# First stage of a gated hybrid layer: raw slots, order of the mod tiles, and work between units

## The edit

The first stage has eight raw slots instead of four, three of the new ones in the room of `hL` (k-tiles 9 and up) and one behind `xT`; later stages keep four. Its loops are written out. Tiles of scale and shift alternate (4, 0, 5, 1, 6, 2, 7, 3), and their rows are gathered in two PSUM banks by turns. The turn of a tile stands after the third unit of the next one. Parameters, x transposes, bias rows, squares and roots stand between units; ScalarE, not VectorE, copies the transposes of x out of PSUM. h is made for four k-tiles as soon as their scale and shift are there: k-tiles 0 to 7 during tiles 5 and 6 of the stage (counted from 0), 8 to 15 after the last unit. VectorE scales with `coef` and the root in one instruction, and the shift is added in the copy to `hH` and in the subtraction to `hL`. The diff is cut; the old blocks are in the kernel above.

```diff
@@ -45,8 +45,9 @@
 COL_P, COL_B, COL_C, COL_H, COL_G = 3 * AW, 3 * AW + PW, 3 * AW + PW + CC, 3 * AW + PW + 2 * CC, 3 * AW + PW + 3 * CC
 PR, SA = slice(0, TP), slice(TP, T)
 RAW = 4
+EARLY_RAW = 8
 SPLIT = (2, 4)
-ADA_PARTS = (0, 2, 4, 6, 8)
+ADA_ORDER = (4, 0, 5, 1, 6, 2, 7, 3, 8)
 UNIT = 8 * P
 
 
@@ -127,18 +128,19 @@
 
     def __init__(self, base, per, it, l):
         self.n = it * per + (base + l)
-        self.raw = (base + l) % RAW
+        self.early = base < U_QKV
+        self.raw = l % EARLY_RAW if self.early else (base + l) % RAW
 
         first = base == U_M and isinstance(it, int) and l < 18
         self.ring = SPLIT[(base < U_QKV or base >= U_M) and not first]
         self.spl = (base + l) % self.ring
-        self.turn = it * (per // RAW) + (base + l) // RAW
-    raw_free = property(lambda s: s.n + 1)
+        self.turn = it + l // EARLY_RAW if self.early else it * (per // RAW) + (base + l) // RAW - (N_ADA * 8 // RAW - N_ADA)
+    raw_free = property(lambda s: s.n + (1 if s.early else 1 + EARLY_RAW - RAW))
     arrived = property(lambda s: s.turn * 16 + 16)
     spl_free = property(lambda s: s.n + 3 - s.ring)
     hi_done = property(lambda s: s.n + 1)
-    lo_done = property(lambda s: s.n + 5)
+    lo_done = property(lambda s: s.n + EARLY_RAW + 1)
     used = property(lambda s: s.n + 3)
 
 
@@ -185,7 +187,8 @@
     hH = place("hH", [P, KD, T], F32R)
     hL = place("hL", [P, KD, T], F32R)
     L0 = at["top"]
-    (xN, xs, cc, sqj), e = region(H0, ("xN", [P, NB, D], F32), ("xs", [NS, D], F32), ("cc", [9, D], F32), ("sqj", [P, D], F32))
+    (xN, xs, cc, gap, *early), e = region(H0, ("xN", [P, NB, D], F32), ("xs", [NS, D], F32), ("cc", [9, D], F32), ("gap", [P, UNIT], F32),
+                                          *[(f"raw{i}", [P, UNIT], F32) for i in range(RAW, EARLY_RAW - 1)])
     assert e <= L0
     (rowsB, rows1, rowsF, rowsC, rowsP), _ = region(
         L0, ("rowsB", [64, P], F32), ("rows1", [80, P], F32), ("rowsF", [88, 3, P], F32), ("rowsC", [16, CC], F32),
@@ -194,6 +197,10 @@
         L0, ("xr", [P, KD, T], F32), ("rb", [P, T], F32),
         ("relb", [33, 12], F32), ("onehot_s", [33, G, BW], F32), ("brows", [HG, G, BW], F32),
         ("ssq", [P, 5], F32), ("rs", [P, 5], F32), ("diag", [P, 5, P], F32), ("xT", [P, KD, T], F32))
+    early.append(place("raw7", [P, UNIT], off=end0))
+    assert end0 + UNIT * 4 <= (nc.sbuf_usable_end - 4 * UNIT * 4) // 32 * 32
+    raws = [raw[:, i, :] for i in range(RAW)] + early
+    sqj = xr[:, KD // 2:, :].rearrange("p k t -> p (k t)")[:, 0:D]
     csig = sqj[0:9, :]
 
     (ns, vn, qk, stage, qB), e1 = region(
...
@@ -330,7 +337,7 @@
             sp.dma_start(dst, src).then_inc(w_raw[u.raw], 16)
 
         def slab(u, w, k0, col, k=8, width=P, off=0, free=False):
-            dst = raw[:, u.raw, off * P:(off + k * width // P) * P].rearrange("p (k n) -> p k n", n=width)
+            dst = raws[u.raw][:, off * P:(off + k * width // P) * P].rearrange("p (k n) -> p k n", n=width)
             load(u, dst, w[:, k0:k0 + k, bass.ds(col, width)], free)
 
         def ada_unit(u, tile, j):
@@ -339,9 +346,9 @@
         sp.dma_start(ident, a["ident"]).then_inc(c_in, 16)
         sp.dma_start(cc[0:1, :], a["c_prompt"]).then_inc(c_in, 16)
         sp.dma_start(cc[1:9, :], a["c_sample"]).then_inc(c_in, 16)
-        with sp.Fori(0, 8) as it:
+        for n in range(N_ADA):
             for l in range(8):
-                ada_unit(Unit(U_ADA, 8, it, l), it, l)
+                ada_unit(Unit(U_ADA, 8, n, l), ADA_ORDER[n], l)
         with sp.Fori(0, 9) as it:
             for l in range(4):
                 slab(Unit(U_QKV, 4, it, l), w_in, 8 * (l % 2), it * 256 + l // 2 * P)
...
@@ -427,13 +434,12 @@
         gp.wait_ge(set_up, 1)
         gp.dma_start(relb[0:32, :], a["rel_bias"]).then_inc(bias_in, 16)
         gp.dma_start(onehot, a["onehot"]).then_inc(bias_in, 16)
-        next_bias_rows(0, 1)
         for b in range(NB):
             gp.dma_start(xN[:, b, :], a["x_prompt"][0, b * P:(b + 1) * P, :]).then_inc(x_in, 16)
         gp.dma_start(xs, a["x_sample"].rearrange("b t n -> (b t) n")).then_inc(x_in, 16)
         gp.dma_start(heads_mask, a["heads"]).then_inc(k_in, 16)
         gp.dma_start(counts, a["counts"]).then_inc(k_in, 16)
-        next_bias_rows(1, 7)
+        next_bias_rows(0, 7)
         gp.wait_ge(mod_tr, 9)
         gp.wait_ge(b_out, 6)
         gp.dma_start(d_bias, brows).then_inc(bias_st, 16)
...
@@ -578,44 +584,75 @@
         for l in range(2):
             hi(Unit(0, 0, 0, l), start=True)
 
-        def tiles(part):
...
+        def squares(b):
+            nc.scalar.activation(sqj, xN[:, b, :], ACT.Square, accum_out=ssq[:, b:b + 1]).then_inc(ssq_done, 1)
+            act.wait_ge(ssq_done, b + 1)
+        def sample_squares():
+            nc.scalar.activation(sqj[0:NS, :], xs, ACT.Square, accum_out=ssq[0:NS, 4:5]).then_inc(ssq_done, 1)
+        def x_copy(n):
+            act.wait_ge(x_tr, n + 1)
+            if n < 16:
+                b, q = n // 4, n % 4
+                nc.scalar.copy(xT[:, 4 * q:4 * q + 4, b * P:(b + 1) * P], X_BANK[n % 4].rearrange("p (k t) -> p k t", t=P)).then_inc(x_out, 1)
+            else:
+                nc.scalar.copy(xT[:, :, SA], Y[:, 1, 0:KD * NS].rearrange("p (k t) -> p k t", t=NS)).then_inc(x_out, 1)
+        def x_roots():
+            act.wait_ge(ssq_done, 5)
+            nc.scalar.activation(rs[:, 0:4], ssq[:, 0:4], ACT.Sqrt, bias=eps, scale=1.0 / D).then_inc(rt_done, 1)
+            nc.scalar.activation(rs[0:NS, 4:5], ssq[0:NS, 4:5], ACT.Sqrt, bias=eps[0:NS], scale=1.0 / D).then_inc(rt_done, 1)
+        def x_root_rows():
+            act.wait_ge(rb_mm, 1)
+            nc.scalar.copy(rb[:, :TP], X[:, 0, :]).then_inc(rb_done, 1)
+            nc.scalar.copy(rb[:, TP:], X[:, 1, 0:NS]).then_inc(rb_done, 1)
+        def bias_copy(i):
+            g, n0, n1 = BIAS_MM[i]
             act.wait_ge(b_mm, i + 1)
             nc.scalar.copy(brows[:, g, n0:n1], BIAS_BANK[i][0:HG, 0:n1 - n0]).then_inc(b_out, 1)
-        act.wait_ge(x_in, 16 * 5)
...
+        def h_samples(j):
+            act.wait_ge(h_pre, 5 * j + 1)
+            o = slice(4 * j, 4 * j + 4)
+            nc.scalar.copy(hH[:, o, SA], xr[:, o, SA]).then_inc(h_hi, 1)
+        def h_prompt(k):
+            act.wait_ge(h_pre, k + k // 4 + 2)
+            nc.scalar.activation(hH[:, k, PR], xr[:, k, PR], ACT.Identity, bias=mods[:, k, 0:1]).then_inc(h_hi, 1)
+        def h_block(n, j):
+            return {(n, 2): lambda: h_samples(j), **{(n, 3 + i): lambda k=4 * j + i: h_prompt(k) for i in range(4)}}
+        between = {(1, 7): lambda: act.wait_ge(x_in, 16 * 5), (3, 0): lambda: x_copy(7), (4, 0): lambda: (x_copy(15), x_copy(16)),
+                   (4, 1): x_roots, (4, 4): x_root_rows,
+                   **{(2, l): lambda l=l: x_copy(l - 1) for l in range(1, 8)},
+                   **{(3, l): lambda l=l: (x_copy(7 + l), squares((l - 1) // 2) if l % 2 else None) for l in range(1, 8)},
+                   **h_block(5, 0), **h_block(6, 1)}
+        between_too = {**{(5, l): lambda l=l: bias_copy(l - 1) for l in range(1, 7)}, (3, 7): sample_squares}
+        for n in range(N_ADA):
+            for l in range(8):
+                lead(U_ADA, 8, n, l)
+                if n and l == 1:
+                    act.wait_ge(w_used, Unit(U_ADA, 8, n - 1, 7).used)
+                    act.wait_ge(mod_tr, n)
+                    nc.scalar.copy(mod_rows[0:18, :], ADA_BANK[(n - 1) % 2][0:18, :]).then_inc(mod_row, 1)
+                if (n, l) in between:
+                    between[n, l]()
+                if (n, l) in between_too:
+                    between_too[n, l]()
+        act.wait_ge(w_used, Unit(U_ADA, 8, N_ADA - 1, 7).used)
+        act.wait_ge(mod_tr, N_ADA)
+        nc.scalar.copy(mod_rows[0:18, :], ADA_BANK[(N_ADA - 1) % 2][0:18, :]).then_inc(mod_row, 1)
+        for j in (2, 3):
+            h_samples(j)
+            for i in range(4):
+                h_prompt(4 * j + i)
 
         act.wait_ge(bias_st, 16)
         for part in range(3):
@@ -831,7 +868,8 @@
         act.activation(dst[:, HALF:T], X[:, 1, 0:HALF], ACT.Sqrt, bias=eps, scale=1.0 / D).then_inc(done, 1)
 
     BIAS_MM = [(g, n0, n1) for g in range(G) for n0, n1 in ((0, 385), (385, BW))]
-    BIAS_BANK = [BS, BO, X[:, 0, :], X[:, 1, :], Y[:, 0, :], Y[:, 1, :]]
+    BIAS_BANK = [BS, BO, X[:, 0, :], X[:, 1, :], Y[:, 1, :], BS]
+    ADA_BANK = (BA, Y[:, 0, :])
     X_BANK = [X[:, 0, :], BS, BO, X[:, 1, :]]
 
 
@@ -841,12 +879,12 @@
         def lo(u):
 
             dve.wait_ge(w_hi, u.hi_done)
-            dve.tensor_tensor(wlo[u.spl], raw[:, u.raw, :], whi[u.spl], ALU.subtract).then_inc(w_lo, 1)
+            dve.tensor_tensor(wlo[u.spl], raws[u.raw], whi[u.spl], ALU.subtract).then_inc(w_lo, 1)
 
         def ada_rest(u):
 
             dve.wait_ge(w_hi, u.hi_done)
-            step(dve.tensor_tensor(rest[u.spl], raw[:, u.raw, :], first[u.spl], ALU.subtract))
```

(216 more changed lines are left out.)

## What the kernel has to compute

```python
D_MODEL, N_MOD = 2048, 6
mod = (jax.nn.silu(c) @ w_ada + b_ada).reshape(nb, N_MOD, 1, D_MODEL)   # c: 9 rows in all
h = rms_norm(x, norm_g[0]) * (1 + mod[:, 1]) + mod[:, 0]
q, k, v, p, gb, gc, hc, gl = jnp.split(h @ w_in, SPLITS, axis=-1)
...  # attention, pooling and conv branches, gates, w_o, then the conv FFN with mod[:, 2:6]
```

## Baseline

| | before |
|---|---|
| median of 3 runs | 3321.83 us |
| lowest, highest | 3316.87, 3325.02 us |
| profiled execution | span 3316.6 us; the run's time nearest to it is 3316.87 us |
| TensorE matmul busy | 3176.4 us (96%) |
| VectorE busy | 1676.2 us (51%) |
| ScalarE busy | 1053.2 us (32%) |
| mean granted TensorE clock | 0.974 |
| moved by the transfers | 401.92 MB, 121 GB/s over the span |

### Its profile

One profiled execution on the slowest core, in us unless ns is written; L12 is line 12 of the kernel. 1 busy time (PEld: TensorE's weight loads), 2 busy tenths in 40 slices (PEclk: granted clock), 3 DMA queues, 4 the chain that ended last, 5 costly groups with the idle time before them and its releaser, 6 DMA issues.

```text
span 3316.6 us, 63018 instructions
## 1 busy us (share of the span) xinstructions
PE 3176.4 (96%) x25411; PEld 3001.7 (91%) x25411; DVE 1676.2 (51%) x2418; ACT 1053.2 (32%) x1474; POOL 106.7 (3%) x197
## 2 busy tenths in 40 slices
PE   5789998988999999999989999999999999999998
PEld 2489998977999999999979999999999999999997
DVE  4752244456666666664355444444444444444445
ACT  3632222223333333333244232322223222232223
POOL 1000001010000000000000000000000000000000
PEclk7799999999999999999989999999999999999999
DMA  7664323234555555555322333232333323333233
GB/s 242 221 208 125 112 83 109 73 117 128 172 167 166 159 165 169 158 168 160 89 90 77 91 91 102 85 96 85 96 91 91 96 85 101 91 87 93 88 93 127
DMA packets 521253, 401.92 MB, mean 121 GB/s; under 512 B 15446, under 2 KB 462106, under 8 KB 520244
## 3 DMA queue, kind: packets, MB, share of 16 engines
q1 hardware_dynamic: 509298, 356.77, 36.5%
q0 software_dynamic: 11792, 42.65, 3.7%
HBM read 383.66 MB, written 20.24 MB: 122 GB/s over the span
## 4 chain that ended last, share of the span: by engine, by line
PE 91%; DVE 4%; DMA 2%; issue 2%; ACT 1%; DVEq 0%; ACTq 0%; SPq 0%
PE X L1447 12%; PE X L1448 12%; PE X L1449 12%; PE Y L1447 11%; PE Y L1449 10%; PE Y L1448 10%; PE BA L1497 2%; PE BS L1447 2%; PE BO L1449 2%; PE BS L1448 2%; PE BS L1449 2%; DMA raw<-in_w_ada 2%; PE BO L1447 1%; PE BO L1448 1%; PE BA L1447 1%
## 5 line engine op out<-in xcount | busy, mean ns | idle before, releaser
L1447 PE MATMUL X<-hH,whi 128*128 128x260 f32 x3232 | 936.8, 290 | 15.9 <-DVE hL L1289 7.3
L844 DVE TENSOR_TENSOR wlo<-raw,whi 128x1024 fp32r<-128x1024 f32 x564 | 681.8, 1220 | 522.7 <-ACT whi L570 518.1
L1448 PE MATMUL X<-hL,whi 128*128 128x260 f32 x3232 | 921.1, 285 | 0.0
L1449 PE MATMUL X<-hH,wlo 128*128 128x260 f32 x3232 | 920.0, 285 | 0.0
L570 ACT CAST whi<-raw 128x1024 fp32r<-128x1024 f32 x564 | 578.3, 1047 | 855.0 <-PE X L1449 306.8
L1447 PE MATMUL Y<-hH,whi 128*128 128x260 f32 x2720 | 776.0, 285 | 0.0
L1449 PE MATMUL Y<-hH,wlo 128*128 128x260 f32 x2720 | 767.4, 282 | 0.0
L1448 PE MATMUL Y<-hL,whi 128*128 128x260 f32 x2720 | 767.3, 282 | 0.0
L1447 PEld LDWEIGHTS X<-hH,whi 128*128 128x128 f32 x3232 | 616.2, 191 | 50.7 <-issue 27.8
L1449 PEld LDWEIGHTS X<-hH,wlo 128*128 128x128 f32 x3232 | 617.6, 191 | 0.0
L1448 PEld LDWEIGHTS X<-hL,whi 128*128 128x128 f32 x3232 | 617.2, 191 | 0.0
(11 more groups left out here) (431 smaller groups left out, 4200.3 us busy)
## 6 DMA issues: line engine op xcount, KB each, us to landing
raw<-in_w_ada SPq DMA_DIRECT2D x192, 512.0 KB, 3.8
raw<-in_w_up SPq DMA_DIRECT2D x176, 512.0 KB, 4.2
raw<-in_w_in SPq DMA_DIRECT2D x164, 512.0 KB, 3.9
raw<-in_w_down SPq DMA_DIRECT2D x88, 512.0 KB, 3.6
raw<-in_w_o SPq DMA_DIRECT2D x32, 512.0 KB, 4.3
k_s<-in_cache_kv_w POOLq DMA_DIRECT2D x48, 128.0 KB, 3.7
d_x<-xT POOLq DMA_DIRECT2D x1, 4160.0 KB, 15.4
xR<-d_x POOLq DMA_DIRECT2D x1, 4160.0 KB, 14.8
```

The lines of the kernel that those rows point to most:

```text
L844: dve.tensor_tensor(wlo[u.spl], raw[:, u.raw, :], whi[u.spl], ALU.subtract).then_inc(w_lo, 1)
L1447: pe.matmul(ps, h, xh, start=first, stop=False)
L1448: pe.matmul(ps, h, xl, start=False, stop=False)
L1449: return pe.matmul(ps, l, xh, start=False, stop=last)
```

## Measured

The kernel now needs 1.2% less time.

| | before | changed |
|---|---|---|
| median | 3321.36 us (4 runs) | 3279.19 us (4 runs) |
| lowest, highest | 3316.87, 3325.02 us | 3277.54, 3281.91 us |
| profiled execution | span 3316.6 us | 3278.44 us, span 3276.9 us |
| mean granted TensorE clock | 0.974 | 0.981 |

The ratio is 0.9879, with a 95% interval of 0.9868 to 0.9891: 42.2 us less. The predicted 3292 us was 13 us too high; the time lies in the range of 3277 to 3308, near its lower end.

A forecast was written before the change was run, and what follows sets the result against it. Transfers were taken to bound the first stage at 133 us (TensorE 117.75); plus 12 for waits, 145 instead of 170 saves 25, the stage's end 5 more: 3322 - 30 = 3292 us, range 3277 to 3308.

The forecast's parts named there:

- no engine held the stage but a loop over four slots: Stage making scale and shift columns: no single engine holds its 170 us; what ends last is a loop over four slots.
- this emptying: First stage: the four-slot loop empties while squares, transposes of x and mod copies stand between whole tiles; no separate size.
- the stage would go from 170 to 145 us, a saving of 25: First stage: with eight slots the loop no longer sets the pace, so 145 instead of 170 us.
- a floor of 133 us: First stage: its 40.3 MB take 133 us at 303 GB/s, the higher of two floors.
- 12 us for waits: First stage: 12 us allowed over the higher floor, as each in-order engine now waits for others inside the run of units.
- TensorE's 117.75 us, the other floor: First stage: TensorE's own work takes 117.75 us, the lower of two floors.
- the end of the stage is worth 5 us: End of the first stage and first chunk: early h saves 5 us in all.
- the wait of 3.55 us: End of the first stage: TensorE's wait of 3.55 us for the first h tile goes.
- the first chunk run dense for 2 us more: First chunk of the projection: with eight k-tiles of h ready it runs dense, giving about 2 us more.
- the last eight k-tiles of h hide behind the first 48 products: Start of the projection: the remaining eight k-tiles, about 1.4 us each on VectorE, hide behind the first 48 matmuls.
- what is saved early reaches the end whole: After the first chunk: everything is as before with TensorE dense, so all 30 us saved reach the end.
- The way to the other side: First stage: clock falls to half and waits hold the splitting engines; then about 3325 us; chance of slower 0.03, same 0.07.

## Afterwards

### Why the prediction was right, and where it was too small

The main cause of the 42.2 us is that the first stage, 64 units of `w_ada` through raw slots, ends 34.5 us sooner: its last product ends at 137.9 instead of 172.4 us. Two parts of the change do this, and each covers part of what the other does. Eight slots in the kernel before, with nothing else, gave 25.3 us. The new order and placement with only four slots gave 28.7 us. Together they gave 42.2, so on top of the placement the slots are worth 10 to 14 us, and on top of the slots the placement is worth 13 to 17 (the lower figures are straight between medians, the higher ones against the kernel before of each round).

**That no engine held the stage but a loop over four slots: right, but only half of it.** With the placement kept and the slots cut from eight to four, the transfers from 20 to 60 us fell from 383 to 302 GB/s, and the kernel took 3289.1 us. But a loop of 4.80 + 1.06 + 1.24 = 7.1 us for four units would pass 64 units in an estimated 114 us, so at that pace it can't be what made the stage last 170. The other half was the work between whole tiles. With four slots as before, the new placement raised the transfers from 117 to 260 GB/s at 60 to 80 us. The chain of waits of the kernel before shows such work between 130 and 146 us (start, length, what):

```profile
130.17 1.11 PE BA L1483 x4
...
134.91 1.71 PE X L1540 x8
...
138.63 1.09 PE Y L1568 x16
...
141.25 2.02 PE X L1574 x8
...
144.54 0.95 ACT whi L570
```

After the product that ends at 131.3 us the turn of a tile, transposes of x, roots and their broadcast follow one another. For 12 us TensorE multiplies nothing with `w_ada`, and the chain splits the next unit only at 144.54 us. The prediction named this emptying but gave it no term of its own. The Trainium skill, page "Perfetto Trace Analysis", section "Optimization Strategy", says that where the most-contended engine changes over time, interleaving the regimes may pay as well as work within each. By that rule the placement should gain; the run with four slots and the new placement agrees, with 28.7 us.

**That the stage would go from 170 to 145 us, a saving of 25: too small, and this is the step that failed.** The sum took 303 GB/s, the rate of the stage's first 47 us in the kernel before, as what the queue can give, made a floor of 133 us of it, and added 12 us for waits. But 303 GB/s was what four slots gave on average, not a limit of the transfers. From 20 to 60 us four slots gave 307 GB/s in the old order of the work and 302 in the new, eight gave 369 and 383. The kernel before showed it too: from 35 to 45 us, with x coming through GpSimd's queue beside the weights, it moved 408 GB/s. At 386 GB/s, the rate of the changed kernel from 40 to 60 us, the 40.3 MB need an estimated 104 us. The stage from 3 us on took 135 us, 2 us over the supposed floor and 10 under the forecast. TensorE's 117.75 us, the other floor, was none either: the same 443 matmuls took 100.53 us, with the granted clock at 0.89 of the stage instead of 0.79.

The Trainium skill, page "DMA: Bandwidth & Descriptors", section "Specifications", gives 435 GB/s as the ceiling of the fabric for a core's 16 engines. By that figure the bytes would need an estimated 93 us. Over stretches of 20 us the traces here stay under it: the highest one, with eight slots alone, reads 405 GB/s at 25 to 45 us. Over 5 us they do not always: the changed kernel, run again, reads 456 GB/s at 145 to 150 us, so stretches that short don't show a ceiling.

**That the end of the stage is worth 5 us: right in size, partly by another way.** The prediction had the wait of 3.55 us for the first h tile go, the first chunk run dense for 2 us more, and the last eight k-tiles of h hide behind the first 48 products. The wait went: the way from the last product to the first of the projection shrank by 3.4 us. The first chunk became 3.1 us shorter, but not denser by its waits: h did not hide whole, as TensorE waited 1.9 us for it in four places, 0.8 in the kernel before. The chunk's products were busy 14.16 instead of 17.87 us, at a granted clock of 0.89 instead of 0.75, which the prediction did not count. That 3.4 and 3.1, less 1.3 lost later, come to 5.2 is in part luck. Nor was h inside the stage free: with all of h made after the last unit, the stage ended 7.9 us sooner, since VectorE had less to do, but the second chunk started 8.1 us later and the kernel took 3283.5 us, about 5 more than the changed one, with intervals that overlap.

**That what is saved early reaches the end whole: right within the noise.** The lead is 37.9 us at the first product of the projection (141.69 instead of 179.59 us), 41.0 at the start of the second chunk and 39.7 at the end of the profiled spans. The 1.3 us lost on the way are small beside the 8.2 us between the fastest and the slowest execution of the kernel before.

**The way to the other side, the clock at half throughout and the splitting engines held up by waits: did not happen.** The clock rose to 0.89.

What stays open is how the placement's share divides. Early h is worth about 5 us. Putting the tile turns back to the ends of tiles cost 2.9 us, not clear of noise, though TensorE's waits for them rose from 2.9 to 13.1 us. The x work, parameters and bias rows moved between units, the earlier loads of x (issued at 8.3 instead of 31.8 us), the order of the tiles and the second PSUM bank were not run alone. Nor is it settled what holds the stage after 46 us. ScalarE was full up to 82 us. With its 17 copies of x given to VectorE the stage ended about 3 us sooner, but the kernel was faster by 2.7 us by the medians, not clear of noise.

### What to carry to other kernels

A rate read from a stage that waits in a ring of buffers is the ring's rate: it can't serve as the floor of the transfers when the change deepens that ring. Take the floor from a stretch in which the queue has as many loads outstanding as the changed kernel will have, or give the range room below it. Two cures for the same idle time do not add up: here 25.3 and 28.7 us made 42.2, so price each with the other in place. A wait that is put back costs only what the slack around it does not hide: 10 us more of waiting for turned rows cost 2.9 us by the medians, not clear of noise.

### What was not expected of the hardware

The mean granted clock of TensorE was higher where the same work stood in less time (1.00 is 2.4 GHz, 0.50 is 1.2 GHz). In the stage it was 0.79 before and 0.89 after, for 443 matmuls in 170 and in 135 us, whose busy time fell from 117.75 to 100.53 us. So TensorE's busy time, read at a low clock, was no floor. The clock was lower where TensorE followed VectorE's pace: 0.66 over 22 us with all of h made late, beside 0.92 for the changed kernel in the same 22 us.
